# Index keys in wider projection chunks, half the keys for the first query tile, and head norms at another place in VectorE's program

**Profiler page.** The page is one execution under the profiler, slowest core; times in us unless marked ns, Lnnn a source line. Parts: engine busy times, 40 slices in busy tenths (PEclk is TensorE's granted clock), DMA queues, the critical chain, the costliest instruction groups (busy, mean ns, idle before and its releaser), DMA issues.

```text
span 1629.6 us, 20177 instructions
## 1 busy us (share of the span) xinstructions
PE 1492.6 (92%) x8400; PEld 1036.6 (64%) x8400; DVE 765.4 (47%) x1467; ACT 319.1 (20%) x653; POOL 22.7 (1%) x41
## 2 busy tenths in 40 slices
PE   8999999999999999999999999999998577566578
PEld 5687889899544788899999445755564133133132
DVE  3647666766756647665766665644331000000001
ACT  2234422122001125421122001334410000000000
POOL 0000000000000000000000001200000000000000
PEclk9999999999999999999999999999999787788789
DMA  8547134445442634224454455745689999999997
GB/s 306 191 159 253 56 104 155 155 156 178 184 155 89 220 127 153 78 81 157 163 188 163 157 197 176 251 152 210 258 320 427 427 427 427 427 428 427 426 420 307
DMA packets 106253, 380.28 MB, mean 233 GB/s; under 512 B 6261, under 2 KB 16629, under 8 KB 95473
## 3 DMA queue, kind: packets, MB, share of 16 engines
q1 hardware_dynamic: 103280, 369.60, 59.3%
q0 software_dynamic: 2880, 9.36, 2.0%
HBM read 377.31 MB, written 5.73 MB: 235 GB/s over the span
## 4 chain that ended last, share of the span: by engine, by line
PE 77%; DMA 17%; DVE 3%; SPq 1%; issue 1%; ACT 1%; DVEq 0%; ACTq 0%
DMA ring<-in_w 17%; PE bank L1446 12%; PE bank L1492 12%; PE bank L1107 10%; PE bank L1114 8%; PE bank L1272 5%; PE bank L1632 4%; PE bank L1246 3%; PE bank L1222 2%; PE bank L1198 2%; PE bank L1389 2%; PE bank L1541 2%; PE bank L1657 1%; PE bank L1419 1%; PE bank L1421 1%; PE bank L1150 1%
## 5 line engine op out<-in xcount | busy, mean ns | idle before, releaser
L1107 PE MATMUL bank<-hT,ring 128*128 128x256 f32 x832 | 186.7, 381 | 0.0
L1107 PEld LDWEIGHTS bank<-hT,ring 128*128 128x128 f32 x832 | 155.5, 190 | 24.1 <-issue 3.4
L1632 PE MATMUL bank<-ring,region 128*32 128x512 f32 x208 | 118.3, 734 | 51.0 <-DMA region<-in_w 51.0
L1632 PE MATMUL bank<-region 128*32 128x512 f32 x512 | 118.5, 735 | 49.6 <-DMA ring<-in_w 49.6
L1492 PE MATMUL bank<-region 128*128 128x512 f32 x320 | 140.6, 592 | 0.0
L1492 PEld LDWEIGHTS bank<-region 128*128 128x128 f32 x320 | 60.5, 190 | 74.6 <-issue 74.6
L1446 PE MATMUL bank<-region 128*128 128x128 f32 x768 | 100.5, 275 | 0.0
L1446 PEld LDWEIGHTS bank<-region 128*128 128x128 f32 x768 | 93.0, 192 | 0.0
L1632 PEld LDWEIGHTS bank<-region 128*32 128x32 f32 x512 | 29.4, 131 | 95.0 <-issue 95.0
L1632 PEld LDWEIGHTS bank<-ring,region 128*32 128x32 f32 x208 | 26.1, 131 | 86.7 <-issue 86.7
L1114 PE MATMUL bank<-ring,region 128*128 128x512 f32 (+2 forms) x224 | 72.2, 479 | 2.7 <-ACT region L1772 1.4
(11 more groups left out here) (467 smaller groups left out, 2497.4 us busy)
## 6 DMA issues: line engine op xcount, KB each, us to landing
region<-in_w SPq DMA_DIRECT2D x48, 2048.0 KB, 35.9
ring<-in_w SPq DMA_DIRECT2D x31, 2048.0 KB, 39.3
ring<-in_w_in SPq DMA_DIRECT2D x27, 2048.0 KB, 8.0
ring<-in_w_up SPq DMA_DIRECT2D x16, 2048.0 KB, 8.2
ring<-in_w_down SPq DMA_DIRECT2D x32, 1024.0 KB, 6.2
own_slot<-in_w SPq DMA_DIRECT2D x8, 2048.0 KB, 43.1
ring<-in_w_out SPq DMA_DIRECT2D x6, 2048.0 KB, 7.9
ring<-in_w_in SPq DMA_DIRECT2D x6, 1536.0 KB, 7.3
```

What stands on the lines that cost most here:

```text
L1107: t = mm(b[:, 0:T], w[:, k, :], act[:, k, :], start=(k == 0), stop=(k == KD - 1))
L1632: t = mm(b[32 * e:32 * e + 32, :], xg[:, k, 32 * e:32 * e + 32], four[e][c][:, 512 * (k % 2):512 * (k % 2) + 512], start=(k == 0), stop=(k ...
```

**Starting point.**

- median of 3 runs: 1631.07 us (1630.53 to 1631.41)
- the profiled execution, its time: 1631.4 us
- its span in the profile: 1629.6 us
- TensorE matmul busy: 1492.6 us (92%)
- VectorE busy: 765.4 us (47%)
- ScalarE busy: 319.1 us (20%)
- chain that ended last: TensorE 77%, DMA 17%, VectorE 3%
- DMA: 380.28 MB, mean 233 GB/s; 426 to 428 GB/s in nine slices of 40.7 us near the end
- mean granted TensorE clock: 0.96

**Reference program.**

```python
h = rms_norm(x, norm_mix[l])
(sq, sk, sv, dq, dk, dv, iq, ik, iw, hq, hf, hi, hg,
 g_sb, g_dsa, g_hg) = split(h @ w_in_l)         # sv 384, dq 384, dk 64, dv 64, iq 512, ik 64, iw 8 columns
q   = partial_rope(rms_norm(heads(dq, 6), qn), pos)
k   = partial_rope(rms_norm(dk), pos)           # one key head for all
q_i = partial_rope(heads(iq, 8), pos)
k_i = partial_rope(ik, pos)
# dsa_attention, for each block of 128 queries
q0, q1 = blk * 128, (blk + 1) * 128
kl = min(T, max(q1, k_top))                     # 128 keys for the first block, 256 for the second
rel = relu(einsum('bqjd,bkd->bqjk', q_i[:, q0:q1], k_i[:, :kl]))
score = einsum('bqj,bqjk->bqk', w_idx[:, q0:q1] * IDX_SCALE, rel)
score = where(s_pos <= t_pos, score, NEG)
top_score, top_idx = top_k(score, 64)
p = softmax(logits of q[:, q0:q1] with the selected keys)
out = p @ selected values
```

**Change tried.** The 64 columns of the index keys now fill the chunk `d` (with `dq` and `dk`), and the values `dv` and the 8 index weights follow `sv` in a chunk `si` of 456 columns. The chunk `ik` of 72 columns is gone. The two mixed chunks are loaded by two and three transfers. For the first query tile, index products, scores, top-k, logits, softmax, transposes and value products of the selected-keys attention cover 128 keys. VectorE does the head norms before it joins the `iq` products; ScalarE's square root for them moves along. The expert buffers' order is renumbered to the ring's new phase.

```diff
-EXP_SLOT = (8, 9, 11, 3, 0, 6, 7, 4, 5, 1, 10, 2)
+EXP_SLOT = (8, 9, 11, 1, 2, 6, 7, 4, 5, 3, 10, 0)
...
-PROJ = (("d", 512, 2), ("iq", 512, 2), ("ik", 72, 2), ("kv", 512, 2), ("hi", 256, 2), ("hg", 256, 2), ("sv", 384, 2),
+PROJ = (("d", 512, 2), ("iq", 512, 2), ("kv", 512, 2), ("hi", 256, 2), ("hg", 256, 2), ("si", 456, 2),
         ("hf", 512, 4), ("hq", 512, 4), ("sk", 384, 3), ("sq", 384, 3))
+COLUMNS = {"d": (("dq", 448), ("ik", 64)), "si": (("sv", 384), ("dv", 64), ("iw", 8))}
...
+            def tiles(self, u):
+                return 1 if self.tag != 2 and self.duos[u][1] == 0 else NT
...
-                duos.append(([(RT[:, pair, :], RT[:, 3, :], v)], i, [[negsel[:, i, :]]] * 2))
+                duos.append(([(RT[:, pair, :], RT[:, 3, 0:P * (i + 1)], v)], i, [[negsel[:, i, 0:P * (i + 1)]]] * 2))
...
+            def load_columns(l, n, ks, loaded):
+                w, at = a["w_in"][l].rearrange("(k p) n -> p k n", p=P), 0
+                for name, cols in COLUMNS[chunks[n][0][1]]:
+                    sp.dma_start(slot(n)[:, ks, at:at + cols], w[:, ks, COL[name]:COL[name] + cols]).then_inc(loaded, 16)
+                    at += cols
...
-                        t = mm(b[:, 0:T], RT[r, 4 + j // 2, i * P:(i + 1) * P], RT[r, 8, :], start=True, stop=True)
+                        wide = P * (i + 1)
+                        t = mm(b[:, 0:wide], RT[r, 4 + j // 2, i * P:(i + 1) * P], RT[r, 8, 0:wide], start=True, stop=True)
...
# ScalarE
-                    free(A_(dv[:, i, :], b[:, 448:512], ACT.Copy, scale=r_[i]), (l, "d", i))
+                    A_(R[:, i, 16, :], b[:, 448:512], ACT.Copy, scale=r_[i])
+                    free(A_(R[:, i, 17, :], b[:, 448:512], ACT.Copy, scale=r_[i]), (l, "d", i))
+                act.wait_ge(head_sums, l + 1)
+                A_(sd14, ss14, ACT.Sqrt, bias=eps_c, scale=1.0 / HD).then_inc(head_std, 1)
                 four = row_m1(l, "iq")
...
# VectorE
                 quarter_sums_of_rows(l, "iq")
-                row_corner_sums(l, "iq")
-                if l == 0:
-                    norm(N_MEM)
-                dve.wait_ge(rows_copied, 2 * l + 1)
-                for n in ("d", "ik"):
-                    for i in range(NT):
-                        dve.wait_ge(*bk.freed((l, n, i)))
-                q7 = R[:, :, 0:7, :]
+                for i in range(NT):
+                    dve.wait_ge(*bk.freed((l, "d", i)))
                 for i in range(NT):
                     t = V.tensor_tensor(sq14[:, i], R[:, i, 0:7, :], R[:, i, 0:7, :], ALU.mult)
                 link(t)
                 V.tensor_reduce(ss14, sq14, AX.X, ALU.add).then_inc(head_sums, 1)
                 quarter_sums_of_rows(l, "hh")
...
                 link(V.tensor_copy(R[:, :, 7, :], R[:, :, 6, :]))
+                row_corner_sums(l, "iq")
+                if l == 0:
+                    norm(N_MEM)
+                dve.wait_ge(rows_copied, 2 * l + 1)
```

More of the change, by code:

```diff
@@ L91, in chunks_of_layer @@
 def chunks_of_layer(l):
-    c = [(n, "w_mem_kv_2", 0, 0, w) if n == "kv" else (n, "w_in", 0, COL["dq" if n == "d" else n], w)
+    c = [(n, "w_mem_kv_2", 0, 0, w) if n == "kv" else (n, "w_in", 0, COL[{"d": "dq", "si": "sv"}.get(n, n)], w)
          for n, w, _ in projections(l)]
@@ L540, in build @@
         for n, c in enumerate(chunks):
-            slot_total[n % SLOTS] += 16 * {"w_br": 3, "w_down": 2}.get(c[2], 1)
+            slot_total[n % SLOTS] += 16 * len(COLUMNS.get(c[0][1], ())) or 16 * {"w_br": 3, "w_down": 2}.get(c[2], 1)
             arrive.append((slot_full[n % SLOTS], slot_total[n % SLOTS]))
@@ L964, in _ @@
             rows = a["x"].rearrange("b (i p) d -> p (b i) d", p=P)
-            first = a["w_in"][0, :, COL["dq"]:COL["dq"] + 512].rearrange("(k p) n -> p k n", p=P)
+            def load_columns(l, n, ks, loaded):
[3 more added lines that the diff above has]
+                    at += cols
             sp.dma_start(x[:, :, 0:512], rows[:, :, 0:512]).then_inc(x_loaded, 16)
-            sp.dma_start(slot(0)[:, 0:4, :], first[:, 0:4, :]).then_inc(first_half_loaded, 16)
+            load_columns(0, 0, slice(0, 4), first_half_loaded)
             sp.dma_start(x[:, :, 512:1024], rows[:, :, 512:1024]).then_inc(x_late_loaded, 16)
-            sp.dma_start(slot(0)[:, 4:8, :], first[:, 4:8, :]).then_inc(arrive[0][0], 16)
-            for n, (_, l, name, r0, kt, c0, w) in enumerate(chunks):
+            load_columns(0, 0, slice(4, 8), arrive[0][0])
+            for n, (key, l, name, r0, kt, c0, w) in enumerate(chunks):
                 if n == 0:
@@ L990, in _ @@
                                      a[name][l, rows, :].rearrange("(t p) n -> p t n", p=P)).then_inc(arrive[n][0], 16)
+                elif key[1] in COLUMNS:
+                    load_columns(l, n, slice(0, KD), arrive[n][0])
                 else:
@@ L1123, in first_rows @@
                 if n == 0:
-                    pe.wait_ge(first_half_loaded, 16)
+                    pe.wait_ge(first_half_loaded, 32)
                 token_major(keys[0], w, act, 0, (0,))
@@ L1149, in attention @@
                                 r = slice(HD * hh, HD * hh + HD)
-                                t = mm(b[hh][:, T * (g - g0):T * (g - g0) + T], q[r, i * P:(i + 1) * P], kk[r, :],
+                                t = mm(b[hh][:, T * (g - g0):T * (g - g0) + P * at.tiles(u)], q[r, i * P:(i + 1) * P], kk[r, :],
                                        start=True, stop=True)
@@ L1158, in attention @@
                         b = bank_of((at.tag, "dt", u, g))
+                        w = P * at.tiles(u)
                         for hh in range(2):
-                            for kt in range(NT):
-                                c = T * (len(segs) * hh + g) + P * kt
-                                t = turn(b[:, T * hh + P * kt:T * hh + P * kt + P], p[:, c:c + P], ident)
+                            for kt in range(at.tiles(u)):
+                                c = w * (len(segs) * hh + g) + P * kt
+                                t = turn(b[:, w * hh + P * kt:w * hh + P * kt + P], p[:, c:c + P], ident)
                         full(t, (at.tag, "dt", u, g))
@@ L1167, in attention @@
                     wait_freed([(at.tag, "dt", u, g) for g in range(len(segs))])
-                    last = NT * len(segs) - 1
+                    nt = at.tiles(u)
+                    last = nt * len(segs) - 1
                     for g, (_, _, v) in enumerate(segs):
-                        for kt in range(NT):
-                            n = NT * g + kt
+                        for kt in range(nt):
+                            n = nt * g + kt
                             for hh in range(2):
-                                c = 2 * T * g + T * hh + P * kt
+                                c = 2 * T * g + P * nt * hh + P * kt
                                 t = mm(b[HD * hh:HD * hh + HD, i * P:(i + 1) * P], v[hh][kt], at.prT[U % 2][:, c:c + P],
@@ L1280, in _ @@
                 first_rows(N_MIX[l], [(l, "d", i) for i in range(NT)], arrived((l, "d")) if l else slot(0), raw_tile)
-                for name, cols, _ in projections(l)[1:7 if l == 0 else 6]:
+                for name, cols, _ in projections(l)[1:-4]:
                     if name == "hi":
@@ L1354, in _ @@
                         if c == 0:
-                            wait_freed([(l, "sv", 0), (l, "sv", 1)])
+                            wait_freed([(l, "si", 0), (l, "si", 1)])
                         pe.wait_ge(sba_ready, l * 3 + c + 1)
@@ L1807, in attention @@
                 segs, i, _ = at.duos[u]
-                U, w = at.first + u, T * len(at.duos[u][0])
+                U, w = at.first + u, P * at.tiles(u) * len(at.duos[u][0])
                 if kind == "dl":
@@ L1823, in attention @@
                         key = (at.tag, "dt", u, g)
-                        free(A_(at.prT[U % 2][:, 2 * T * g:2 * T * g + 2 * T], read(key)[:, :], ACT.Copy), key)
+                        two = 2 * P * at.tiles(u)
+                        free(A_(at.prT[U % 2][:, 2 * T * g:2 * T * g + two], read(key)[:, 0:two], ACT.Copy), key)
                 elif kind == "dp" and u % 2 == 1:
@@ L1859, in _ @@
                              (0, "kv", i))
-                act.wait_ge(head_sums, l + 1)
-                A_(sd14, ss14, ACT.Sqrt, bias=eps_c, scale=1.0 / HD).then_inc(head_std, 1)
                 four = row_m1(l, "hh")
@@ L1868, in _ @@
                 for i in range(NT):
-                    free(A_(sv[:, i, :], read((l, "sv", i))[:, 0:384], ACT.Copy, scale=r_[i]), (l, "sv", i))
+                    b = read((l, "si", i))
+                    A_(dv[:, i, :], b[:, 384:384 + HD], ACT.Copy, scale=r_[i])
+                    A_(iw[:, i, :], b[:, 384 + HD:456], ACT.Copy, scale=rs_idx[:, l, i:i + 1])
+                    free(A_(sv[:, i, :], b[:, 0:384], ACT.Copy, scale=r_[i]), (l, "si", i))
                 if l == 0:
@@ L1933, in _ @@
                             act.wait_ge(rel_used, n - 1)
```

(21 more changed lines are left out.)

**After the run.** New time over old: 1.0027, so close to no change.

The changed kernel takes 1635.81 us (median; 1634.14 to 1636.61) against 1630.76 us of the kernel before (1630.22 to 1632.38): a ratio of 1.0027, with a 95% interval from 1.0020 to 1.0034. It is slower by 0.27%. Its profiled execution has a span of 1633.9 us, where the one before had 1629.6.

A forecast was written before the change was run, and what follows sets the result against it. TensorE was taken to pace the layers, VectorE only for short pieces. Savings of 1.5 and 4.0 us a layer, about 11 us, less 2 to 3, about 1 and perhaps 0.5, plus under 1, gave 1623.5 us (1619.5 to 1628.5).

The forecast's parts named there:

- the estimate of when VectorE would free the banks of the index queries: Layer 0: VectorE does next weights' sums and head norms first, frees at 41 us; TensorE stalls 2 to 3 us.
- The strongest way to the other side: Layer 0: VectorE waits for late weights with index banks held, similar stalls in layer 1; 1635 us; chance of slower 0.06.
- similar stalls in layer 1: Part of the case for 1635 us: stalls like layer 0's wait for late weights occur in layer 1 too.
- What the wider chunk is worth in the projections: Projections: separate index chunk's 3.52 us goes, 72 more value columns add 2.05 us; net 1.5 us less a layer.
- What 128 keys are worth in the attention: Selected-keys attention, first tile: half-width logit, index and value products and transposes save 4.0 us a layer.
- the level products: Products where VectorE keeps step with TensorE; about 1 us of the gain is lost there.
- What the move gives in layer 1: Layer 1: the head norms' move lets VectorE finish ahead of TensorE, worth under 1 us.
- What the split first load costs: Start of the kernel: the split first load may cost 0.5 us.
- Where a layer's time goes in the end: Expert stage: its weight transfers wait for buffers freed earlier, so time won in the layers moves the end by as much.

**Why the prediction was wrong.**

**The main cause.** Forecast were 1623.5 us, 7 us faster; measured were 1635.81 against 1630.76, 5 us slower. In layer 0 VectorE's new order puts the sums over the weights of `hi` and `hg` ahead of the joining of the `iq` products (the adds that put the quarter products together), which frees the accumulator banks that TensorE needs next. Those weights land at 38.9 us, VectorE stands still for 9.4 us with the `iq` banks held, and TensorE idles for 10.9 us at the transposes of the memory rows and then runs at half clock for a while. With these sums alone moved behind the joins, in layer 0 only, the kernel took 1622.27 us: 13.5 us less than the changed kernel, and 9.0 less than the kernel before, which took 1631.23 us beside it. With the head norms' move alone on the kernel before, it took 1643.87 us, 12.6 us more.

**The step that failed** is the estimate of when VectorE would free the banks of the index queries: 41 us, and from it a stall of 2 to 3 us. The bank that TensorE waited for was freed at 49.0 us and the joining ended at 49.3. The estimate counted VectorE's own work, four sums and the norms, and took the weights as present. It did not ask when `hg` lands. VectorE's own work was sized about right: taking its 9.4 us of waiting off, the joining would have ended near 40 us and TensorE would have idled for 1.5 us (49.3 and 10.9 less 9.4; an estimate from these rows). With the order of VectorE kept and the 2 MB of kv weights issued behind `hi` and `hg`, its sums started 6.2 us earlier, TensorE's wait fell to 4.1 us, and the kernel took 1629.57 us. When `hg` lands could have been estimated from the kernel before: its first load of 1 MB behind kv was issued at 25.6 us, and the slices of its page show 306 GB/s in the first 40.7 us. In the changed order about 12 MB stand in the queue up to and including `hg` (both halves of x 1 MB, `d` 2, `iq` 2, constants about 2, memory 1, kv 2, `hi` 1, `hg` 1), and at 306 GB/s they take about 40 us. It landed at 38.9.

**The strongest way to the other side was named**, with the right mechanism and 1635 us as its time, and was given a chance of 0.06 for slower. How much that wait costs should have been found, by the sum of bytes above, before the chance was set. The second half of it, similar stalls in layer 1, did not happen: TensorE has no such wait there, and layer 1's projections are 2.35 us shorter than before. So it is luck in part that 1635 us came so near: it counted on stalls in layer 1 that did not come. It is luck too that the kernel without the stall, at 1622.27 us, lies so near the forecast of 1623.5: that sum had a stall of 2 to 3 us in it, and about 2.4 us more from the attention than was measured.

**What the wider chunk is worth in the projections** was forecast at 1.5 us a layer, and sized well as far as the products go. The separate chunk of index keys had held TensorE for 3.52 us; 72 more columns in the value chunk took 1.92 us (10.32 to 12.24), where 2.05 were forecast. That is 1.6 us a layer. Not all of it came through: with the head norms at their old place, so without the stall, the stretch up to layer 0's first `hf` product is 1.08 us shorter than before (80.87 to 79.79), and layer 1's projections are 0.60 us shorter (39.21 to 38.61).

**What 128 keys are worth in the attention** was mis-sized. Forecast were 4.0 us a layer, less about 1 us for both layers lost in the level products, where VectorE keeps step with TensorE; measured were 2.3 us in layer 0's mixer (446.61 to 444.28) and 2.3 in layer 1's (149.75 to 147.08, without the 0.4 us of a wait for VectorE that went as well). A logit product pair over 128 keys takes 0.42 us, 0.21 less than over 256, where a time of 0.22 was assumed from another 64-row product. That product stood with 0.22 us in the chain only because it overlaps the one ahead of it; in the timeline of the kernel before it starts at 622.92 us, ahead of the end of that one at 623.11, and takes 0.42 us too. The value products lose 0.22 us each (0.59 to 0.37), where half was forecast, and the transposes 0.22 each, as forecast. Of the eight index products, the first four went from 1.14 to 0.72 us, and the next four not at all: there TensorE waits 0.5 us for ScalarE's copy, which waits for VectorE's scores. Three logit products, three sets of transposes, three value products and the index products come to 2.4 us, which is what was measured. TensorE's waits for VectorE in the level products are 0.6 us in all, against 0.2 before.

**What the move gives in layer 1** was forecast at under 1 us. With the move undone in both layers the changed kernel took 1624.12 us, and with it kept but harmless in layer 0 1622.27: it is worth 1.85 us. Undone, it makes TensorE wait 1.5 us for the `hi` and `hg` sums in layer 1. The move and the wider chunk need each other there: layer 1's projections took 39.21 us before, 38.57 with the move alone, 38.61 with the wider chunk and no move, and 36.86 with both.

**What the split first load costs** was forecast at 0.5 us. Nothing of it shows clear of the scatter: the products of `iq`, which follow those of the split chunk, started at 25.15 to 25.78 us in the four profiled runs with the split load, and at 25.40 and 24.86 in the two without. A cost of a few tenths is not excluded.

**Where a layer's time goes in the end**: the expert stage was expected to follow the layers. It does: from the middle of layer 1's mixer to the end the kernels took 913.16 and 912.65 us, and with the stall taken away 912.46.

**What to carry to other kernels.**

Before work is moved forward in an engine's program, list the loads that the moved work, and all that now stands ahead of the release of a bank, waits for, and add up the bytes that are queued ahead of each. An engine that runs in program order passes the wait for a late load on to whoever needs what it holds: here 9.4 us in which VectorE waited for `hg` became 10.9 us in which TensorE waited for VectorE. When an order pays in one layer and costs in another (1.85 us against 13.5 here), give the layers different orders.

**What the runs showed that was not expected.**

The idle time of TensorE cost more than itself in each of the three runs that had the stall. In the changed kernel TensorE did nothing from 38.3 to 49.2 us, the granted clock fell to 0.50, and the kv projection behind it took 16.05 us where it takes 13.97. With the weights brought earlier the idle stretch at the banks was only 4.1 us, with a short one of 2.15 us close behind, and the clock fell as well; the windows of that run (stretch, its length, busy us of PE, PEld, DVE, ACT and POOL with instruction counts, granted TensorE clock, DMA share, GB/s):

```profile
42.00:48.00 6.00, 2.86 (x10) 1.70 (x11) 2.81 (x7) 4.75 (x9) 0.00 (x0) 0.68 0.62 161
48.00:54.00 6.00, 6.00 (x12) 2.67 (x11) 2.81 (x8) 0.51 (x3) 0.00 (x0) 0.75 0.00 0
54.00:60.00 6.00, 6.00 (x15) 2.66 (x15) 0.00 (x0) 0.69 (x1) 0.00 (x0) 1.00 0.00 0
```

The kv projection took 16.36 us there, so on that projection 6.8 us less of waiting bought nothing back. Where only 1.74 us of idleness stood ahead of it, the projection took 13.97 us.

The loss does not follow the length of the idle time. With the move alone on the kernel before, TensorE idled for 12.08 us and the clock stood at 0.50 too. The 16 transposes behind that took 3.58 us where they take 1.91, but the clock was at 1.00 again when the kv projection started, and that took 13.97 us. So the low clock cost about 1.7 us there, about 3.0 in the changed kernel (0.9 on eight transposes, 2.1 on the projection) and 2.4 with the weights brought earlier. Why it returned sooner in one run than in another, these runs do not show.

The Trainium skill, in "TensorE: Matmul & The Clock Gate", Part 1, says that "the default state is throttled, and activity releases the throttle". The rows above agree: the granted clock was 0.50 behind the idle stretch and 1.00 again after more products had run.

A 1 MB load of 1 KB pieces took 13.5 us from its issue to its landing (25.34 to 38.85), because of what was queued ahead: the windows show DMA at 349 to 395 GB/s from 24 to 36 us. Issued at nearly the same time but with 2 MB of kv behind it and not in front, it let VectorE start 6.2 us earlier (issued at 25.97, in use at 32.78). The Trainium skill, in "DMA: Bandwidth & Descriptors", "Queues, rings and completion order", says that each of the engines takes the descriptors of one issuing queue in ring order, and this pair of runs agrees.
